# Squares of two norms moved among the down projections, kept in f32, and summed on the vector engine before one statistics matmul

**Profile.** The page is one execution under the profiler, slowest core; times in us unless marked ns, Lnnn a source line. Parts: engine busy times, 40 slices in busy tenths (PEclk is TensorE's granted clock), DMA queues, the critical chain, the costliest instruction groups (busy, mean ns, idle before and its releaser), DMA issues.

```text
span 1551.5 us, 25520 instructions; the slowest of 8 cores (1543.5 to 1551.5 us)
## 1 busy us (share of the span) xinstructions
PE 1446.7 (93%) x7864; PEld 647.5 (42%) x7864; DVE 899.0 (58%) x1761; ACT 850.4 (55%) x1359; POOL 456.2 (29%) x391
## 2 busy tenths in 40 slices
PE   4689899999999999999999999999999999999997
PEld 1334443444434444344434444344443444344443
DVE  2475664444965378743775449652686437754872
ACT  3155666335774276643774367742766427752761
POOL 0000452302642036400552025410364004520570
PEclk9799999999999999999999999999999999999999
DMA  8695996559877975447544476345653475334642
GB/s 181 154 240 141 237 190 171 109 147 223 241 220 172 247 230 170 141 145 200 173 161 142 133 216 199 131 154 153 202 186 129 142 207 177 123 129 156 191 157 75
DMA packets 59843, 267.40 MB, mean 172 GB/s; under 512 B 6976, under 2 KB 19520, under 8 KB 35392
## 3 DMA queue, kind: packets, MB, share of 16 engines
q1 hardware_dynamic: 54816, 231.17, 47.4%
q0 software_dynamic: 4896, 34.61, 13.5%
HBM read 242.29 MB, written 40.37 MB: 182 GB/s over the span
## 4 chain that ended last, share of the span: by engine, by line
PE 59%; DVE 13%; ACT 11%; issue 9%; DMA 5%; SPq 1%; POOL 1%; DVEq 0%; ACTq 0%; POOLq 0%
PE ps L477 38%; PE ps L605 18%; DVE acc L906 3%; ACT mx L641 2%; DVE acc L902 2%; PE ps L545 2%; DMA ring<-w_all 2%; DVE xb L779 2%; DMA tiles_s<-tiles 1%; ACT bb L729 1%; DVE ed L927 1%; ACT L653 1%; DMA scr<-ring 1%; ACT acc L619 1%; DVE vt L828 1%
## 5 line engine op out<-in xcount | busy, mean ns | idle before, releaser
L477 PE MATMUL ps<-y,ring 128*128 128x512 bf16 x3584 | 809.4, 385 | 23.3 <-DVE vt L828 6.9
L477 PEld LDWEIGHTS ps<-y,ring 128*128 128x128 bf16 x3584 | 349.9, 99 | 461.3 <-issue 69.1
L982 POOL TENSOR_TENSOR acc<-acc,bb 128x510 f32<-128x510 f32 x176 | 223.8, 1272 | 769.5 <-DVE acc L902 768.6
L605 PE MATMUL ps<-g,ring 128*128 128x512 bf16 x1408 | 310.4, 379 | 0.3 <-issue 0.3
L957 POOL TENSOR_TENSOR g<-acc 128x510 bf16<-128x510 f32 x176 | 223.6, 1272 | 7.5 <-ACT acc L619 7.2
L605 PEld LDWEIGHTS ps<-g,ring 128*128 128x128 bf16 x1408 | 137.7, 98 | 166.9 <-issue 1.2
L779 DVE SCALAR_TENSOR_TENSOR y<-xb,vecs_s,st_r 128x512 bf16<-128x512 f32 x128 | 86.2, 747 | 132.6 <-ACT st_r L656 132.6
L641 ACT ACTIVATE mx<-xb 128x512 bf16<-128x512 f32 x184 | 98.9, 615 | 108.9 <-PE ps L477 82.3
L727 ACT ACTIVATE acc<-ps,vecs_s 128x510 f32<-128x510 f32 x176 | 137.0, 778 | 37.6 <-PE ps L477 28.0
L909 DVE SCALAR_TENSOR_TENSOR acc<-ps,vecs_s,acc 128x510 f32<-128x510 f32 x176 | 131.7, 748 | 19.0 <-DVE acc L906 0.9
L732 ACT ACTIVATE acc<-ps,vecs_s 128x510 f32<-128x510 f32 x176 | 138.0, 784 | 3.7 <-PE ps L477 3.7
(11 more groups left out here) (123 smaller groups left out, 1009.0 us busy)
## 6 DMA issues: line engine op xcount, KB each, us to landing
ring<-scr SPq DMA_DIRECT2D x138, 1024.0 KB, 5.4
ring<-w_all POOLq DMA_DIRECT2D x30, 1024.0 KB, 14.8
scr<-ring SPq DMA_DIRECT2D x21, 1024.0 KB, 10.8
ash<-a SPq DMA_DIRECT2D x128, 135.0 KB, 5.7
xb<-xs SPq DMA_DIRECT2D x33, 512.0 KB, 6.9
outT<-xb SPq DMA_DIRECT2D x64, 256.0 KB, 6.3
ring<-scr SPq DMA_DIRECT2D x12, 768.0 KB, 4.2
ring<-w_all POOLq DMA_DIRECT2D x4, 768.0 KB, 13.1
```

The costliest lines, as they stand in the source:

```text
L477: mm = pe.matmul(out, lhsT, rhs, start=(i == 0), stop=(i == len(pairs) - 1))
L605: mm = pe.matmul(psb[b][:, :], rv[:, c, i * 128:(i + 1) * 128], g[:, f0 + c, :], start=f0 + c == 0, stop=f0 + c == NFC - 1)
L982: pool.tensor_tensor(out=ag[:, 2:TT], in0=ag[:, 2:TT], in1=bbuf[jj % 2][:, 2:TT], op=ALU.add).then_inc(p_add, 1)
```

**Old kernel.**

| what | value |
|---|---|
| median of 3 runs | 1551.71 us (1550.62 to 1552.33) |
| profiled execution: its time, its span | 1553.05 us, 1551.5 us |
| spans of the 8 cores | 1543.5 to 1551.5 us |
| TensorE matmul busy | 1446.7 us (93%), 7864 matmuls |
| VectorE busy | 899.0 us (58%) |
| ScalarE busy | 850.4 us (55%) |
| GpSimd busy | 456.2 us (29%) |
| mean granted TensorE clock of this core | 0.978 |
| statistics matmuls of the 128x512 squares in `mx` | 184 |
| chain that ended last | PE 59%, DVE 13%, ACT 11%, issue 9%, DMA 5% |

**Computes.**

```python
def rms_norm(x, g):
    xf = x.astype(jnp.float32)
    r = lax.rsqrt(jnp.mean(xf * xf, axis=-1, keepdims=True) + NORM_EPS)
    return (xf * r).astype(x.dtype) * g
...
y = rms_norm(h, mix_norm_g[l])                       # g1
z = jnp.einsum("bsd,de->bse", y, w_in[l]) + b_in[l]  # "in", "invv"
...                                                  # conv group and gMLP group
h = h + jnp.einsum("bse,ed->bsd", mixed, w_out[l])   # "out"
y2 = rms_norm(h, ffn_norm_g[l])                      # g2
up = causal_dwconv(jnp.einsum("bsd,df->bsf", y2, w_up[l]), conv_f_w[l], conv_f_b[l])  # "up"
gate, val = up[..., :D_FF], up[..., D_FF:]
h = h + jnp.einsum("bsf,fd->bsd", jax.nn.silu(gate) * val, w_down[l])                 # "dn"
...
return rms_norm(h, final_norm_g)                     # g3
```

**Patch.** For g1 of tiles 3 to 8 and g2 of tiles 2 to 8 (13 of the 26 norms), the squares are written in f32 into eight buffers of the up stage (`acc`, `bbuf`), which are free once the last gate product of the tile is done; they no longer wait for the output projection's reads of `mx`. The vector engine adds the eight up in a chain of seven additions, the last of which writes bf16 into `mx[:, 0]`, and one matmul takes the place of eight. The squares of g1 move from slot 12 to slot 11. The additions are the vector engine's part of the "stat" stage, whose place in the list is unchanged.

```diff
+def summed(which, ti):
+
+    return (which == "g1" and ti > 2) or (which == "g2" and ti > 1)
...
                 n1 = norm_order("g1", far)
-                put(12, n1[0])
+                put(11, n1[0])
                 put(12, n1[1], n1[2], n1[3], n2[0])
                 put(13, n2[1], ("in", far, 0))
                 put(14, n2[2], n2[3], ("in", far, 1))
...
+        squares = [acc[i][j][:] for i in range(NSET) for j in range(2)] + [bbuf[0][:], bbuf[1][:]]
...
         def sq_of(which, ti, k):
 
+            if summed(which, ti):
+                return squares[k]
...
-                    group(stage, [(onesm[:], sq_of(which, ti, k)) for k in range(KD)], bank(stage)[:, 0:T],
-                          [(a_sq, m * KD + k + 1) for k in range(KD)])
+                    if summed(which, ti):
+                        group(stage, [(onesm[:], mx[:, 0, :])], bank(stage)[:, :], [(d_sums, 7 * sums_no[which, ti] + 7)])
+                    else:
+                        group(stage, [(onesm[:], sq_of(which, ti, k)) for k in range(KD)], bank(stage)[:, 0:T],
+                              [(a_sq, m * KD + k + 1) for k in range(KD)])
...
-                    if which == "g1":
-                        if ti > 2:
-                            act.wait_ge(*full_of(("out", ti - 1, 7)))
-                    if which == "g2":
+                    if summed(which, ti):
+                        act.wait_ge(p_g, up_no(ti - 2 if which == "g1" else ti - 1, NFC - 1) + 1)
+                        if sums_no[which, ti] > 0:
+                            act.wait_ge(d_sums, 7 * sums_no[which, ti])
+                    elif which == "g2":
                         act.wait_ge(*full_of(("out", ti, 7)))
...
+                elif kind == "stat" and summed(stage[1], stage[2]):
+                    _, which, ti = stage
+                    m, no = norm_no[which, ti], sums_no[which, ti]
+                    dve.wait_ge(*full_of(("out", ti - 1 if which == "g1" else ti, 7)))
+                    for k in range(1, KD):
+                        dve.wait_ge(a_sq, m * KD + k + 1)
+                        if k > 1:
+                            dve.wait_ge(d_sums, 7 * no + k - 1)
+                        dve.tensor_tensor(out=mx[:, 0, :] if k == KD - 1 else squares[0], in0=squares[0], in1=squares[k],
+                                          op=ALU.add).then_inc(d_sums, 1)
```

More of the change, by code:

```diff
@@ L276, in build_nc @@
     plan = bank_plan(order)
+    sums_no = {s[1:]: m for m, s in enumerate(x for x in order if x[0] == "sq" and summed(x[1], x[2]))}
     norm_no = {s[1:]: m for m, s in enumerate(x for x in order if x[0] == "sq")}
@@ L330, in build_nc @@
         d_y = sem("d_y")
+        d_sums = sem("d_sums")
         a_gv = sem("a_gv")
```

**After the run.** Change in run time: +4.2%.

The changed kernel takes 1616.7 us (median; before, on the same chip, 1551.4 us): 65.3 us more, a ratio of 1.0423 with a 95% interval of 1.0411 to 1.0435. In some executions of every kernel the cores of one die or of both show a lower clock and the time is longer; ratios and times here leave those out, and the rows shown come from cores that did not show it. The profiled execution took 1616.68 us, its slowest core has a span of 1615.1 us, and the eight cores span 1607.6 to 1615.1 us: all of them lost alike.

What follows compares the result with a forecast made beforehand. TensorE, busy for 93% of the span, was taken as the bound. To the 1551.4 us before, six tiles add 62 us and tile 7 some 7 us, less 3 us for the first tile: 1618 us, range 1597 to 1633.

Steps and rivals of the forecast that it cites:

- Matmuls saved: TensorE at the 13 summed norms: one matmul for eight gains about 1.5 us a norm, 20 us in all.
- The seven additions: VectorE's chain at each summed norm: passes of 0.69 us, each starting 0.17 us after the one before, about 6.0 us.
- The wait: TensorE after g1's down unit: through near 858.6, it waits 11.5 us for the g2 additions, which end near 870.1.
- The low clock after it: TensorE's matmuls after the g2 pause run slower: 2.3 us more, read from 64 matmuls after 3.76 us of idling.
- The sum for a tile: Each of six tiles was to lose about 10.3 us, together 62 us.
- The tile with g2 alone: Tile 7, where only g2 is summed: some 7 us more.
- The first tile: Weights still arrive by casts there, and part of the loss may hide behind them: 3 us taken off.
- its strongest rival: VectorE reaches the g2 additions before its other work, so TensorE gains 20 us: 1533 us; chance of faster 0.03.

**Why the prediction was right.**

The forecast was 1618 us, slower, and 1616.7 us was measured. The main cause of the outcome is the one that it named: at each of the seven summed g2 norms TensorE waits for VectorE's additions, 11.0 us in five of six tiles and 71.3 us in all, because they stand behind the y pass of g1 and four down additions in VectorE's order, and because the g2 statistics stand ahead of the input projection in TensorE's. That it is this wait and not the additions themselves is shown by the run that only moved the g2 statistics behind two more matmul stages: with the same additions it took 1532 us, 85 us less than the changed kernel and 1.2% less than the kernel before; the move alone, in the kernel before, changed nothing (ratio 0.9996).

Point by point, for one tile from the start of the g1 statistics to the next down unit (16.25 us before, 26.13 us after):

- Matmuls saved. The forecast had 1.5 us a norm. For g1 it is 1.73 to 0.21 us in the trace, 1.5 us; for g2 2.44 to 0.38 us, 2.1 us, because the eight matmuls of before were also paced by ScalarE's squares. With g1 alone summed the kernel took 1544.8 us, 0.4% less than the kernel before (interval 0.2% to 0.6%); here the gain is real, and the additions are hidden.
- The seven additions. Forecast 6.0 us in a chain, measured 5.5 us (891.43 to 896.89): 0.69 us each, but 0.10 us between them and not the 0.17 us that another dependent pair had shown. The Trainium skill ("VectorE: DVE Perf Modes", section "The TRN2 errata — SBUF-src ops pay a fixed extra latency per instruction") gives (N + 151) / 0.96 GHz for an f32 addition, 691 ns for 512 elements; the trace has 692 ns in the middle, 681 to 693.
- The wait. Forecast 11.5 us, measured 11.0 us, shorter by the quicker chain. In the second of the six tiles it was 9.9 us, because there TensorE came later: it had waited 0.9 us for weights.
- The low clock after it. Forecast 2.3 us, taken from a 3.8 us pause elsewhere in the kernel before, measured 2.3 us (32 matmuls in 9.35 us for 7.07 us; 9.25 to 9.35 us in the six tiles). It follows the pause: the granted clock is 0.50 for the later part of it and for 4 us behind it. That there is a price was right; that its size fits is luck. The pause that it was read from is the dearest of six in that trace, whose 64 matmuls took 14.97 to 16.48 us, and the mean of the six would have given 1.4 us.
- The sum for a tile: 11.0 + 2.3 - 1.5 - 2.1 = 9.7 us, 9.9 us measured; 10.3 us was forecast. Six tiles give 59 us.
- The tile with g2 alone. Forecast about 7 us, measured 6.4 us: from the end of its down unit to the next up stage 20.7 us before and 27.1 us after (1465.62 - 6.39 to 1486.30). Six tiles and this one are 65.7 us; 65.3 us were measured.
- The first tile. The forecast took off 3 us because weights still arrive there by casts. That step failed: its wait was 11.0 us and its stretch 9.9 us longer, like the others. The two misses, half a microsecond too much a tile and 3 us too little here, nearly cancel, so that the forecast is within 1.3 us is in part luck.

The outcome that the forecast named as its strongest rival, g2 additions ready when TensorE comes to them and 1533 us, did not happen in the change, since nothing moves them forward on VectorE. Nearly that time, 1532 us, was measured once TensorE was made to come later.

**What to carry to other kernels.**

When work is taken from the engine that sets the end and given to one with spare time, look up where the new work stands in that engine's order, and when the first engine will ask for the result: VectorE was busy for only 58% of the span, and still TensorE stood 11.0 us a tile before it had done these additions. When engines walk one list in order, a hand-over needs as much other work of the consumer ahead of it as the producer still has to do; here moving one statistics stage two units down the list turned 4% of loss into 1.2% of gain. Price a wait of TensorE with the low clock behind it, and read that price from all pauses of the same trace, not from one.

**What the runs showed of the hardware.**

The same short pause of TensorE had very different prices. In the kernel with g1 alone summed, at the norm behind the convolution, two waits of 3.49 us each in the same execution:

```profile
441.12 1.01 PE L574 MATMUL ps<-y,ones 128*128 128x512 bf16 x2 [3.49 <-ACT y L711]
441.93 16.54 PE L487 MATMUL ps<-y,ring 128*128 128x512 bf16 x64
...
1346.46 0.59 PE L574 MATMUL ps<-y,ones 128*128 128x512 bf16 x2 [3.49 <-ACT y L711]
1346.89 13.98 PE L487 MATMUL ps<-y,ring 128*128 128x512 bf16 x64
```

The same 64 matmuls took 16.54 us behind the first and 13.98 us behind the second. The granted clock was 0.50 from 442 to 446 in the first tile, and 1.00 from 1340 to 1360 in the second. In the kernel before they took 14.97 to 16.48 us behind six waits of 3.46 to 3.76 us. So a comparison of two kernels can hold a few microseconds that come from pauses which the change did not touch: here 3.2 us over six tiles, half of the 6 us that summing g1 alone gained.
